# Rotary shifts on SyncE, unscaled copies of solved values, and small operations of the convolution and head stages moved

**Profiler page.** One profiled execution on the slowest core, in us unless ns is written; L12 is line 12 of the kernel. 1 busy time (PEld: TensorE's weight loads), 2 busy tenths in 40 slices (PEclk: granted clock), 3 DMA queues, 4 the chain that ended last, 5 costly groups with the idle time before them and its releaser, 6 DMA issues.

```text
span 2443.3 us, 34370 instructions
## 1 busy us (share of the span) xinstructions
PE 2300.7 (94%) x13528; PEld 1843.6 (75%) x13528; DVE 1115.9 (46%) x1994; ACT 875.2 (36%) x2378; POOL 1139.5 (47%) x674
## 2 busy tenths in 40 slices
PE   8988999998999899999999899999989999999997
PEld 6876777777777788888778677777767777888886
DVE  4657766764444331110156566677544547211103
ACT  3544444455651111110046445444656512111100
POOL 5442332333436556666555423323334365766664
PEclk9999999999999999999999999999999999999998
DMA  4221111111113223332222111111111142323322
GB/s 146 70 70 39 52 53 41 44 44 44 53 53 138 95 87 98 99 96 95 92 100 78 61 41 43 53 46 51 44 40 53 53 155 87 101 98 95 112 95 78
DMA packets 53887, 182.64 MB, mean 75 GB/s; under 512 B 7520, under 2 KB 8160, under 8 KB 53728
## 3 DMA queue, kind: packets, MB, share of 16 engines
q1 hardware_dynamic: 44496, 160.71, 20.4%
q10 hardware_dynamic: 9232, 19.74, 2.7%
HBM read 169.94 MB, written 4.19 MB: 71 GB/s over the span
## 4 chain that ended last, share of the span: by engine, by line
PE 78%; DVE 13%; ACT 5%; issue 2%; DMA 1%; POOL 1%; ACTq 0%; DVEq 0%; SPq 0%; POOLq 0%
PE PS L566 21%; PE PS L568 20%; PE PS L567 20%; DVE Y L1707 3%; PE PS L931 2%; PE PS L998 2%; PE PS L945 1%; DVE conv_acc L1611 1%; ACT DT L1206 1%; PE PS L809 1%; PE PS L891 1%; DMA w_raw<-stream 1%; DVE V L1695 1%; PE PS L820 1%; PE PS L879 1%
## 5 line engine op out<-in xcount | busy, mean ns | idle before, releaser
L527 POOL TENSOR_SCALAR wh<-w_raw 128x1024 fp32r<-128x1024 f32 (+1 forms) x255 | 277.5, 1088 | 1122.4 <-DMA w_raw<-stream 1121.9
L530 POOL TENSOR_TENSOR wl<-w_raw,wh 128x1024 fp32r<-128x1024 f32 (+1 forms) x255 | 613.1, 2404 | 21.3
L566 PE MATMUL PS<-xh,wh 128*128 128x512 f32 x1440 | 599.9, 417 | 17.4 <-issue 5.5
L568 PE MATMUL PS<-xl,wh 128*128 128x512 f32 x1440 | 569.7, 396 | 0.0
L567 PE MATMUL PS<-xh,wl 128*128 128x512 f32 x1440 | 567.9, 394 | 0.0
L566 PEld LDWEIGHTS PS<-xh,wh 128*128 128x128 f32 x1440 | 275.3, 191 | 75.1 <-issue 12.1
L568 PEld LDWEIGHTS PS<-xl,wh 128*128 128x128 f32 x1440 | 273.9, 190 | 60.6
L567 PEld LDWEIGHTS PS<-xh,wl 128*128 128x128 f32 x1440 | 275.7, 191 | 46.2
L1611 DVE SCALAR_TENSOR_TENSOR conv_acc<-PS,cw,conv_acc 128x510 f32<-128x510 f32 x192 | 143.9, 749 | 144.0 <-ACT conv_acc L1169 138.8
L1951 DVE TENSOR_TENSOR hf<-sg,PS 128x512 f32<-128x512 f32 x44 | 30.3, 688 | 355.9 <-PE PS L568 355.9
L1842 DVE SCALAR_TENSOR_TENSOR x<-x,PS 128x1024 f32<-128x1024 f32 x12 | 14.6, 1220 | 269.1 <-PE PS L568 269.0
(11 more groups left out here) (276 smaller groups left out, 4365.1 us busy)
## 6 DMA issues: line engine op xcount, KB each, us to landing
w_raw<-stream SPq DMA_DIRECT2D x254, 512.0 KB, 3.5
w_raw_spare<-stream SPq DMA_DIRECT2D x46, 512.0 KB, 3.4
x<-x_in ACTq DMA_DIRECT2D x6, 512.0 KB, 7.4
qx<-qx ACTq DMA_DIRECT2D x48, 64.0 KB, 2.0
raw<-raw ACTq DMA_DIRECT2D x32, 64.0 KB, 2.0
ln_g<-ln_rows ACTq DMA_DIRECT2D x4, 512.0 KB, 4.4
ln_b<-ln_rows ACTq DMA_DIRECT2D x4, 512.0 KB, 5.5
x_park<-x ACTq DMA_DIRECT2D x4, 512.0 KB, 4.3
```

What stands on the lines that cost most here:

```text
L527: nc.gpsimd.tensor_scalar(wh[s][:, w], w_raw[s][:, w], 1.0, 1.0, ALU.mult, ALU.mult).then_inc(w_hi_done, 1)
L530: nc.gpsimd.tensor_tensor(wl[s][:, w], w_raw[s][:, w], wh[s][:, w].bitcast(F32), ALU.subtract).then_inc(split_done, 1)
L566: mm(o, ah, bh, start=first, stop=False)
L568: return mm(o, ah, bl, start=False, stop=last)
```

**Old kernel.**

| What | Before |
|---|---|
| Median of 3 runs | 2444.99 us (2444.01 to 2447.15) |
| The profiled execution's own time | 2445.12 us |
| Its span in the trace | 2443.3 us |
| TensorE (PE) products busy | 2300.7 us (94%), 13528 |
| VectorE (DVE) busy | 1115.9 us (46%) |
| ScalarE (ACT) busy | 875.2 us (36%) |
| GpSimd (POOL) busy | 1139.5 us (47%) |
| Mean granted TensorE clock | 0.983 |

**Task.**

```python
qkv_dn = jax.nn.silu(depthwise_conv_centred(qkv_dn, conv_w))
q_dn = l2_normalize(q_dn) * (DN_HEAD_DIM ** -0.5)
k_dn = l2_normalize(k_dn)
...
lmat = jnp.where(strict, beta[..., :, None] * kk * decay, 0.0) + eye
t_inv = lax.linalg.triangular_solve(
    lmat, jnp.broadcast_to(eye, lmat.shape), left_side=True, lower=True,
    unit_diagonal=True)
...
def step(state, inp):
    u_n, w_n, qk_n, qd_n, kd_n, gl_n = inp
    v_new = u_n - jnp.einsum("bhcd,bhde->bhce", w_n, state)
    o_n = (jnp.einsum("bhcd,bhde->bhce", qd_n, state)
           + jnp.einsum("bhij,bhje->bhie", qk_n, v_new))
    state = (state * jnp.exp(gl_n)[..., None, None]
             + jnp.einsum("bhcd,bhce->bhde", kd_n, v_new))
    return state, o_n
...
def apply_rope(x, cos, sin):
    x1, x2 = jnp.split(x, 2, axis=-1)
    c = cos[None, :, None, :].astype(x.dtype)
    s = sin[None, :, None, :].astype(x.dtype)
    return jnp.concatenate([x1 * c - x2 * s, x2 * c + x1 * s], axis=-1)
```

**Change tried.** The four 32-row shifts of each rotary tile, and the four shifts of keys, are issued by SyncE, behind a weight load, and no longer by ScalarE. In a state step, ScalarE evicts the solved values once, unscaled (TR), where it made two scaled copies (VN, VS); the scales now lie in the keys (kb, kn) and in QKT, which carries a negative beta, so that outputs are subtracted. The next head's query product goes behind step 3. In the convolution stage the sums are turned and split earlier, VectorE scales the first head's queries and keys, and the first head's beta scaling goes between the last two convolutions. NAl is made at the front of a head, its decays are made one direction for each step, and the first layer's first pair runs one unit after the other.

```diff
+            def shift_halves(l, j):
+
+                straight, turned = side_tiles(j)
+                sp.wait_ge(side_raw, l * len(SIDE) + j + 1)
+                for a in range(4):
+                    to, of = (slice(32 * q, 32 * q + 32) for q in (a, a ^ 1))
+                    sp.dma_start(turned[to], straight[of]).then_inc(side_shift[j % 2], 16)
+                if j == 3:
+                    sp.wait_ge(rope_done, roped(l, 1))
+                    for g in range(GROUPS):
+                        of, to = ((slice(a * HD, (a + 1) * HD)) for a in (g % 2, 1 - g % 2))
+                        sp.dma_start(kz[to, g, :], kz[of, g, :]).then_inc(k_shift, 16)
+
             for l in range(0, DEPTH):
...
                     sp.dma_start(w_raw[s][:], stream[l, u % UNITS // 2, u % 2, :, :]).then_inc(loaded[s], 16)
+                    f = BEFORE[u] - l * UNITS - U_QKV
+                    if 0 <= f < U_FILL and FILL[f][0] in "qk":
+                        shift_halves(l, SIDE.index(FILL[f]))
...
                         ins.then_inc(unit_done, 1)
-                for k in range(KT):
-                    pe.wait_ge(x_lo, lo_count + k + 1)
-                    step(0, k)
-                    if k > 0:
-                        step(1, k - 1)
-                step(1, KT - 1)
+                late = KT if first_pair == 0 else 1
+                for k in range(KT + late):
+                    if k < KT:
+                        pe.wait_ge(x_lo, lo_count + k + 1)
+                        step(0, k)
+                    if k >= late:
+                        step(1, k - late)
...
                             decay_sums()
-                        if i == 8 and s == 0:
+                        if i == 7 and s == 0:
                             turn_sums()
...
                             c = step if r == 0 else CHUNKS - 1 - step
-                            pe.wait_ge(vn_ready[r], n * 4 + step + 1)
+                            pe.wait_ge(tr_out[r], n * 4 + step + 1)
                             if step > 0:
                                 pe.wait_ge(o1_ready[r], n * 3 + step)
-                            mm(PS[:, 2 + r, P:2 * P], QKT[s][r][:, c, :], VN[r][:], start=True,
+                            mm(PS[:, 2 + r, P:2 * P], QKT[s][r][:, c, :], TR[r][:], start=True,
                                stop=True).then_inc(o_mm[r], 1)
...
                             for r in range(2):
-                                pe.wait_ge(vs_ready[r], n * 3 + step + 1)
-                                mm(PS[:, r, P:2 * P], kn[s][:, chunk[r], :], VS[r][:], start=True,
+                                pe.wait_ge(tr_out[r], n * 4 + step + 1)
+                                if step == 0:
+                                    pe.wait_ge(kb_ready[r], n + 1)
+                                keys = kb[:, chunk[0], :] if r == 0 else kn[s][:, chunk[1], :]
+                                mm(PS[:, r, P:2 * P], keys, TR[r][:], start=True,
                                    stop=True).then_inc(st_mm[r], 1)
...
                             front_rows(n + 1, 0)
-                        if more and step == 2:
+                        if more and step == 3:
                             front_products(n + 1, 1 - s, 5)
...
                             j = SIDE.index((kind, n))
-                            straight, turned = side_tiles(j)
+                            straight = side_tiles(j)[0]
                             if j >= 2:
                                 act.wait_ge(rope_done, roped(l, min(j, ROPED + 1) - 2))
-                                if j == 3:
-                                    for g in range(GROUPS):
-                                        of, to = ((slice(a * HD, (a + 1) * HD)) for a in (g % 2, 1 - g % 2))
-                                        act.dma_start(kz[to, g, :], kz[of, g, :]).then_inc(k_shift, 16)
                             elif l > 0:
                                 act.wait_ge(x_parked, l * CHUNKS * 16)
                             nc.scalar.copy(straight, src).then_inc(side_raw, 1)
                             act.wait_ge(side_raw, l * len(SIDE) + j + 1)
                             if kind == "v":
                                 act.sem_inc(fill_free[p % 2], 1)
-                                continue
-
-                            for a in range(4):
-                                to, of = (slice(32 * q, 32 * q + 32) for q in (a, a ^ 1))
-                                act.dma_start(turned[to], straight[of]).then_inc(side_shift[j % 2], 16)
                     acted[0] = max(acted[0], upto)
...
-                def front_decays(m, t):
-
-                    for r in range(2):
+                def front_decays(m, t, directions=(0, 1)):
+
+                    for r in directions:
                         edge = P - 1 if r == 0 else 0
...
                         keep_tokens(i - 1, s, i <= HEADS)
-                        conv_activate(i, s)
                         if i == U_QKV // 2 - 1 and s == 0:
                             front_decays(l * HEADS, 0)
+                        conv_activate(i, s)
                     if i == 1:
...
                     if i == 10:
-                        act.wait_ge(gate_dve, l * 19 + 19)
-                        front_scaled(0, 0, qn)
-                        front_scaled(0, HEADS, kn[0])
                         front_turned(l * HEADS, 0)
...
                         for r in range(2):
-                            c = chunk[r]
                             act.wait_ge(tr_mm[r], n * 4 + step + 1)
-                            if step == 0:
-                                act.wait_ge(bdl_done, n * 2 + r + 1)
-                            A(VN[r][:], PS[:, r, 2 * P:3 * P], ACT.Copy,
-                              scale=ht[s][:, T_BETA, r, c:c + 1]).then_inc(vn_ready[r], 1)
-                            if step < CHUNKS - 1:
-                                A(VS[r][:], PS[:, r, 2 * P:3 * P], ACT.Copy,
-                                  scale=bdl[s][r][:, c:c + 1]).then_inc(vs_ready[r], 1)
+                            copy(TR[r][:], PS[:, r, 2 * P:3 * P]).then_inc(tr_out[r], 1)
                         if step in (1, 2) and not more:
...
                             if more:
-                                front_decays(n + 1, 1 - s)
-                            fill_out(ISSUED[h, "S0"])
+                                front_decays(n + 1, 1 - s, (0,))
+                            else:
+                                fill_out(ISSUED[h, "S0"])
                             if not more:
                                 head_out(6)
                                 z_out(7)
                         if step == 2:
+                            if more:
+                                front_decays(n + 1, 1 - s, (1,))
                             fill_out(ISSUED[h, "S1"])
...
+                fill_out(ORDER.index(("v", 0, FILL.index(("v", 0)))) + 1)
                 act.wait_ge(rno_dve, l * 4 + 4)
                 head_out(HEADS - 1)
-                fill_out(ORDER.index(("v", 0, FILL.index(("v", 0)))) + 1)
                 probabilities(0)
...
                                           tab[:, bass.ds(h, 1)].rearrange("p a k r c -> p (a k r c)")).then_inc(head_cols, 1)
-
-                def front_nat(m, t, r):
-
+                    if m > m0:
+                        return
+                    for u, dst in ((0, qn), (HEADS, kn[t])):
+                        src = raw[:, bass.ds(h + u, 1), :, :].rearrange("p a c t -> p (a c) t")
+                        TT(dst[:], src, cols(rn[:, bass.ds(h + u, 1), :].rearrange("p a c -> p (a c)")),
+                           ALU.mult).then_inc(qk_normed, 1)
+
+                def front_beta(m, t, r):
                     dve.wait_ge(decay_done, m * 2 + r + 1)
                     TT(TMP[r][:], DT[r][:], cols(ht[t][:, T_NEG_BETA, r, :]), ALU.mult).then_inc(beta_decay, 1)
+
+                def front_nat(m, t, r):
+
                     dve.wait_ge(beta_decay, m * 2 + r + 1)
...
                     dve.wait_ge(kq_done, m + 1)
-                    TT(QKT[t][r][:], DT[r][:], bank(5), ALU.mult).then_inc(qkt_done, 1)
+                    dve.wait_ge(beta_decay, m * 2 + r + 1)
+                    TT(QKT[t][r][:], TMP[r][:], bank(5), ALU.mult).then_inc(qkt_done, 1)
                 def front_start(m, t):
                     for r in range(2):
                         dve.wait_ge(nat_done, m * 2 + r + 1)
+                        dve.wait_ge(qkt_done, m * 2 + r + 1)
                         TT(Y[r][:], NAT[r][:], rows(y_mask[r][0]), ALU.mult).then_inc(y_upd[r], 1)
                     for r in range(2):
                         dve.wait_ge(na_hi, m * 2 + r + 1)
                         TT(X[r][:], NAh[r][:], rows(x_mask[r][0]), ALU.mult).then_inc(x_upd[r], 1)
+                        dve.wait_ge(y_upd[r], m * 7 + 1)
+                        TT(NAl[r][:], bank(4 + r), NAh[r][:], ALU.subtract).then_inc(na_lo, 1)
+
+                def scaled_keys(m, t):
+
```

(50 more changed lines are left out.)

**Effect.** Run time went down by 1.8%.

The kernel takes 2400.68 us, the median of 4 runs (2399.97 to 2402.73), where the kernel before took 2444.5 us beside it. The ratio is 0.9820, with a 95% interval of 0.9803 to 0.9837: 43.8 us less. The profiled execution took 2399.97 us, its span is 2398.2 us, and the mean granted clock rose from 0.983 to 0.989.

The account below looks back on a forecast made before the run. TensorE was taken as the bound, busy 2300.7 of 2443.3 us, with only its gaps and the lowered clock to win. Terms 19 + 6 + 6 + 6 + 3 - 3 = 37 us gave 2408 us, range 2392 to 2427.

Parts of the forecast that it names:

- The main cause: First head's queries and keys, near the convolutions' end: VectorE scaling and earlier sum-splitting remove TensorE's wait; 19 us over two layers.
- The end of the convolutions: Wait for NAT, 7.4 us, and the clock dip behind it shrink as beta scaling leaves that chain; 6 us.
- The subtraction for NAl: Level 1 of the heads: the 9.3 us wait for NAl mostly goes, as the subtraction moves ahead of the levels; 6 us.
- the one on the state steps: State steps: one plain copy halves ScalarE's part, so the 7.1 us wait behind VS nearly goes; 6 us.
- The rotary shifts leaving ScalarE: Rotary shifts move off ScalarE, but GpSimd and SyncE have slack; nothing gained.
- The first pair's order: First pair of the convolutions: its order hides 3.6 us of the longest GpSimd wait, 5.9 us; 3 us gained.
- The 3 us set against the earlier turn of the sums: Convolution stage: turned sums come one pair earlier and may be waited for; a loss of 3 us.
- The feared way to a slower kernel: SyncE, held until evictions, issues weight loads late, starving TensorE about 1 us per 20 shifted tiles; about 2465 us, slower 0.04.

**Why the prediction was right.**

The forecast was 2408 us, in a range of 2392 to 2427 us, and the kernel takes 2400.68 us after 2444.5 us. The main cause was named, but of the further terms one had the wrong sign and one was probably missed. That the sum came near is in part luck: the levels of the heads won 16.6 us, where 6 us were counted for them, and the state steps lost 3.0 us, where 6 us were to be won.

The main cause is the scaling of the first head's queries and keys near the end of each convolution stage, together with the earlier splitting of the decay sums. TensorE stood 7.7 and 7.9 us before their turn, and restarted at a lowered clock, 0.55 on average over 10 us. With only these two parts put into the kernel before, it took 2426.46 us beside 2447.22 us: 20.8 us, or nearly half of the whole gain. The two need each other. With the scaling put back on ScalarE the changed kernel took 2418.6 us, and with the splitting put back it took 2411.31 us, as VectorE then came late both to the scaling and to the next taps. The prediction gave this 19 us; the traces show 10.6 and 11.0 us in the two layers between the turns of tokens around it. This step held.

The end of the convolutions was to bring 6 us, as the beta scaling leaves the chain to NAT. From the products of the decay rows to the first level, the traces show it shortened by 3.3 us in the first layer and by 2.2 us in the second. The wait for NAT fell from 7.4 to 2.1 us, and that for QKT behind it rose from 1.0 to 3.0 us. The size fits; that the beta scaling made it was not shown, as no run moved that alone. With only the two parts of the main cause the wait for NAT was 7.7 us, so it is not theirs.

The subtraction for NAl, which is what the half-precision copy NAh leaves over, moved ahead of the levels, was to bring 6 us. With it put back alone, the levels took 5.0 us more. This step held.

The step that failed is the one on the state steps: one plain copy in place of two scaled ones was to win nearly all of the 7.1 us that TensorE waited behind VS, 6 us. The wait did go, but the steps became 3.0 us slower, and TensorE now waits 15.7 us for S, the state. VectorE updates S behind NAT, and NAT waits for the key product: in a head of either kernel the update starts 2.6 us behind the start of that product. In that head TensorE's next product, of S and kT, started 3.86 us behind the key product in the kernel before, and starts 3.01 us behind it now, as soon as S is there; it does so too with the query product put back. Ahead of it the kernel before ran the query product, about 0.9 us; the change puts this behind step 3, and so empties the stretch that the copy shortened. The prediction had no term for this move. With the query product and the decays put back, the kernel took 2391.33 us, 9.3 us less than the changed kernel, and its steps took 296.8 us. That is 3.5 us less than the 300.3 us of the kernel before, which is what the copy and the change's other parts in the steps win, and 6.5 us less than with the two moved.

The rotary shifts leaving ScalarE were to bring nothing, and this was probably the second miss. The traces show 2.4 to 3.6 us of ScalarE for each group of four issues. In four heads such a group stood ahead of an eviction that the levels waited for; these heads lost 7.6 us, of which the run with the subtraction for NAl put back can explain 2.4. The remaining 5.2 us fit the shifts, but no run moved the shifts alone, so this share is not shown. Two more heads lost 2.3 us each, of which that run explains 0.5; in the kernel before two 128x4 edge scales there took 2.42 us beside a GpSimd pass, and V came late. This too was read from the traces alone, and about 2.8 us of the levels' gain stay without a named cause.

The first pair's order was to bring 3 us, and this was too little. In the traces the first turn of tokens starts 4.9 us earlier, and with the interleaving put back the 3.7 us wait for GpSimd's split returned and the kernel took 2405.57 us. The 3 us set against the earlier turn of the sums were not needed: TensorE has no wait there.

The feared way to a slower kernel, weight loads held back by SyncE, does not show: TensorE's wait for GpSimd's split weights fell from 5.9 to 1.9 us, of which the first pair's order is 3.6 us, and the time outside the convolutions and heads changed by 0.6 us.

**What to carry to other kernels.**

When the bound engine waits for one engine at one place, ask what the next product there would wait for: removing the first wait wins only the time up to the second. Independent work stands best in a gap that stays. The traces, though no run alone, also suggest that a queue that evicts for the critical path should not issue transfers between its evictions.

**What the runs showed of the hardware.**

The same VectorE multiplication of 128x512 elements, with both inputs in SBUF, took 684 ns in the changed kernel, between two GpSimd passes, and 2866 ns in the run with the splitting put back, where a GpSimd pass over a weight had begun 0.08 us earlier; both layers show it. A 128x4 multiplication of the edge scales has a median of 154 ns and a longest of 2346 ns in the kernel before. The Trainium skill, "SBUF — State Buffer", section "Who interferes with whom", says that a VectorE instruction with two SBUF inputs contends with a GpSimd instruction that reads SBUF. This case agrees: the late one ended 0.55 us after GpSimd's pass, so nearly all of its extra 2.2 us was waiting.

Four issues of a small transfer (64 KB each by the page of the profile) held ScalarE for 2.4 to 3.6 us, though each landed in 2.0 us. SyncE is held as long by the same ones, 2.4 to 3.3 us in the changed kernel, but it evicts nothing, and no wait of TensorE grew behind its weight loads.

A short gap of TensorE did not always cost the same. Before the decay sums it waited 1.5 us in the first layer and 1.9 us in the second, in both kernels. The stretch between the turns of tokens around that gap took 9.71 and 8.51 us before, and 8.11 and 10.16 us after: the clock fell behind it in one layer of each kernel, to 0.83 on average over 10 us, and stayed at 1.00 behind the other. With only the two parts of the main cause it took the longer time in both layers, 9.73 and 10.15 us. So a difference of up to 2 us in this stretch says nothing about a change.
